# A nine-block weight ring, overlaid work buffers, and sample rows transposed from the column

**Profiler page.** The page is one execution under the profiler, slowest core; times in us unless marked ns, Lnnn a source line. Parts: engine busy times, 40 slices in busy tenths (PEclk is TensorE's granted clock), DMA queues, the critical chain, the costliest instruction groups (busy, mean ns, idle before and its releaser), DMA issues.

```text
span 1010.2 us, 13724 instructions; the slowest of 8 cores (1003.7 to 1010.2 us)
## 1 busy us (share of the span) xinstructions
PE 832.0 (82%) x5638; PEld 429.3 (42%) x5638; DVE 297.9 (29%) x594; ACT 241.3 (24%) x378; POOL 289.5 (29%) x456
## 2 busy tenths in 40 slices
PE   8799999999999999999989658666666666666664
PEld 6577666666666666666643112111111111111111
DVE  4741545454634164545434040000000000000012
ACT  4133344344424243445231011000000000000000
POOL 2235252625352425252520012222222222200001
PEclk9999999999999999999999989999999999999998
DMA  9999999999999999999999999999999999999997
GB/s 284 339 322 307 331 341 345 330 337 338 337 325 327 341 341 331 339 339 338 316 333 341 341 330 344 343 335 337 345 342 318 348 344 340 332 336 333 324 341 283
DMA packets 47662, 335.86 MB, mean 332 GB/s; under 512 B 5296, under 2 KB 6384, under 8 KB 8048
## 3 DMA queue, kind: packets, MB, share of 16 engines
q1 hardware_dynamic: 47312, 333.92, 98.0%
q10 hardware_dynamic: 288, 1.06, 0.4%
HBM read 329.90 MB, written 5.06 MB: 332 GB/s over the span
## 4 chain that ended last, share of the span: by engine, by line
PE 52%; DMA 43%; DVE 3%; SPq 1%; issue 1%; ACT 0%; DVEq 0%; ACTq 0%
DMA w_raw<-in_weights 43%; PE acc L681 24%; PE grp L692 8%; PE grp L693 7%; PE grp L694 7%; PE turned L713 2%; PE ssd L800 1%; PE ssd L770 1%; PE ssd L790 1%; DVE x L1083 1%; PE ssd L737 0%; DVE w_low L997 0%; SPq L589 0%; PE ssd L762 0%; DVE dt_steps L1027 0%
## 5 line engine op out<-in xcount | busy, mean ns | idle before, releaser
L681 PE MATMUL acc<-w_raw,x 128*36 128x512 f32 (+1 forms) x704 | 170.8, 601 | 91.2 <-DMA w_raw<-in_weights 86.8
L692 PE MATMUL grp<-x_pack,w_high 128*128 128x258 f32 x640 | 186.2, 291 | 1.8 <-DVE w_low L997 1.8
L693 PE MATMUL grp<-x_pack,w_high 128*128 128x258 f32 x640 | 182.3, 285 | 0.0
L694 PE MATMUL grp<-x_pack,w_low 128*128 128x258 f32 x640 | 180.4, 282 | 0.0
L1318 POOL TENSOR_TENSOR w_low<-w_raw,w_high 128x384 fp32r<-128x384 f32 x81 | 108.9, 1354 | 228.1 <-ACT w_high L848 228.1
L681 PE MATMUL acc<-w_raw,x_back 128*50 128x512 f32 x704 | 164.3, 601 | 0.0
L692 PEld LDWEIGHTS grp<-x_pack,w_high 128*128 128x128 f32 x640 | 120.7, 189 | 29.7 <-issue 24.8
L681 PE MATMUL acc<-w_raw,hidden 128*36 128x512 f32 x344 | 84.7, 599 | 47.4 <-DMA w_raw<-in_weights 47.4
L681 PEld LDWEIGHTS acc<-w_raw,x 128*36 128x36 f32 x704 | 34.5, 114 | 209.2 <-DMA w_raw<-in_weights 158.3
L694 PEld LDWEIGHTS grp<-x_pack,w_low 128*128 128x128 f32 x640 | 122.4, 191 | 0.0
L693 PEld LDWEIGHTS grp<-x_pack,w_high 128*128 128x128 f32 x640 | 121.6, 190 | 0.0
(11 more groups left out here) (210 smaller groups left out, 726.5 us busy)
## 6 DMA issues: line engine op xcount, KB each, us to landing
w_raw<-in_weights SPq DMA_DIRECT2D x306, 1024.0 KB, 15.6
w_raw<-in_weights SPq DMA_DIRECT2D x3, 768.0 KB, 23.3
state_s<-in_state SPq DMA_DIRECT2D x1, 2048.0 KB, 17.3
out_ssm_p<-state_p SPq DMA_DIRECT2D x1, 2048.0 KB, 22.4
out_ssm_s<-state_s SPq DMA_DIRECT2D x1, 2048.0 KB, 23.6
x_raw<-in_x ACTq DMA_DIRECT2D x2, 516.0 KB, 9.6
x_raw<-in_x SPq DMA_DIRECT2D x2, 516.0 KB, 11.2
w_raw<-in_weights SPq DMA_DIRECT2D x2, 512.0 KB, 13.8
```

Of the source, the lines that this page charges most:

```text
L681: ins = pe.matmul(acc_of(n)[at:at + slab_tokens(n), 0:cols], standing(kind, i, k), raw[:, place_of(s), j * cols:(j + 1) * cols], start=k < ...
L692: pe.matmul(out, whi[:, SPLITS[s] % HIGHS, c], x_pack[:, k, 0, :], start=first, stop=False)
L693: pe.matmul(out, whi[:, SPLITS[s] % HIGHS, c], x_pack[:, k, 1, :], start=False, stop=False)
L694: ins = pe.matmul(out, wlo[:, place_of(s), c], x_pack[:, k, 0, :], start=False, stop=last)
```

**Old kernel.**

- median of 3 runs: 1009.93 us (1009.82 to 1012.04)
- profiled execution, its own time: 1012.07 us
- its span (slowest core; all cores 1003.7 to 1010.2): 1010.2 us
- busy: PE, PEld, DVE, ACT, POOL: 832.0, 429.3, 297.9, 241.3, 289.5 us
- moved by DMA: 335.86 MB, mean 332 GB/s
- chain that ended last: PE 52%, DMA 43%, DVE 3%

**Task.**

```python
proj = x @ w_in
z, xbc, dt_raw, pool_in, gate_raw = jnp.split(proj, IN_SPLITS, axis=-1)
xbc, new_conv = causal_dwconv(xbc, s_conv, conv_w, conv_b)
xs, bm, cm = jnp.split(silu(xbc), ...)
y, new_ssm = ssd_scan(xs, dt, a, bm, cm, s_ssm)       # sample token: s = s*exp(dt a) + dt*x*B ; y = s.C
y = gated_rmsnorm(y + d_skip * xs, z, norm_w)
y_a = y @ w_br
y_b, new_pool = pool_mix(pool_in, s_pool, start_pos, w_pool, pool_scale)
g_a, g_b = jnp.split(jax.nn.sigmoid(gate_raw + b_gate), 2, axis=-1)
x1 = layer_norm(ALPHA * x + (g_a * y_a + g_b * y_b) @ w_out, ln1_g, ln1_b)
h, new_ffn = causal_dwconv(x1 @ w_up, s_ffn, fconv_w, fconv_b)
x2 = layer_norm(ALPHA * x1 + (silu(hg) * hv) @ w_down, ln2_g, ln2_b)
```

**Modification.** RING goes from 8 to 9. To make room, `c_step`, `window_a` and `window_b` lie where `x_dt_end` and the old diagonals lay, `c_in` lies on the dt buffers' end of the arena, `state_add` and `branch_b` are gone (`state_c` and `pooled` are used in their place), and GpSimd waits for what was there before. `sample_diagonals` goes; TensorE transposes the sample token's column, read with a stride of zero over 128 columns.

```diff
-RING = 8
+RING = 9
...
-    ("act", "decays_first", "end", 0), ("act", "decays_second", "end", 1), ("pool", "sample_diagonals", "end", 2), ("pe", "b_and_rows", "first", 0),
+    ("act", "decays_first", "end", 0), ("act", "decays_second", "end", 1), ("pe", "b_and_rows", "first", 0),
...
-        yb = sb("branch_b", [KT, N])
...
-        uc = sb("c_in", [2 * GT, CB])
...
         head_rhs = sb("dt_by_tile", [2, G * GT])
+        uc = sb("c_in", [2 * GT, CB])
         place[0] = at_dt
         xdt = sb("x_dt", [2, GT * P])
+        at_xde = place[0]
         xde = sb("x_dt_end", [2, GT * P])
-        diag = sb("diagonals", [2, P])
+        place[0] = at_xde
+        cstep = sb("c_step", [GT, R])
+        place[0] = at_xde
+        wa = sb("window_a", [GT, PU])
+        wb = sb("window_b", [GT, PU])
+        place[0] = at_xde + 4 * 2 * GT * P
         bc = sb("sample_rows", [2, P])
         dx = sb("sample_dx", [GT])
...
-        tm = sb("state_add", [GT, P])
-        place[0] = max(end, place[0])
         ty = sb("state_c", [GT, P])
...
             def b_and_rows(g):
                 b = bs[:, B_AT[g]]
-                pe.wait_ge(diag_ready, g + 1)
                 pe.wait_ge(cbm_ready, g + 1)
-                pe.matmul(ssd[:, 2 * P:4 * P], ones, diag.rearrange("p a n -> p (a n)"), start=True, stop=True
-                          ).then_inc(rows_mm, 1)
+
+                pe.transpose(ssd[:, 2 * P:3 * P], b[:, SEQ:T].to_broadcast([P, P]), ident)
+                pe.transpose(ssd[:, 3 * P:4 * P], cc[:, g, Q:R].to_broadcast([P, P]), ident)
...
-                    dve.tensor_tensor(yb[:, part], slab_out(n, 0, N), scale, ALU.mult).then_inc(slab_summed, 1)
+                    dve.tensor_tensor(pooled_all[:, part], slab_out(n, 0, N), scale, ALU.mult).then_inc(slab_summed, 1)
...
             def convolve_c(r):
...
+                pool.wait_ge(ch_ready, 1)
...
-            def sample_diagonals(g):
-                pool.wait_ge(b_ready, g // PER_B + 1)
-                pool.wait_ge(c_ready, 2)
-                at_least(pool, rows_mm, g)
-                pool.tensor_tensor(diag[:, 0], ident, bs[:, B_AT[g], SEQ:T].to_broadcast([P, P]), ALU.mult)
-                pool.tensor_tensor(diag[:, 1], ident, cc[:, g, Q:R].to_broadcast([P, P]), ALU.mult).then_inc(diag_ready, 1)
...
             def x_to_end_second(g):
                 x_to_end(g, 1)
+                groups[0] = g + 1
...
             def sample_state(g):
...
-                then(pool.tensor_tensor(tm, per_token(bc[:, 0], GT), per_tile(dx, P), ALU.mult))
-                then(pool.tensor_tensor(state[:, g], state[:, g], tm, ALU.add))
                 at_least(pool, red_done, g)
+                then(pool.tensor_tensor(ty, per_token(bc[:, 0], GT), per_tile(dx, P), ALU.mult))
+                then(pool.tensor_tensor(state[:, g], state[:, g], ty, ALU.add))
...
             def window_means(r):
                 part = pu[:, 4 * r:4 * r + 4]
                 wait_summed(pool, "pool", r)
+                pool.wait_ge(ch_ready, 1)
+                at_least(pool, st_mm, groups[0])
```

More of the change, by code:

```diff
@@ L500, in bass_hybrid_layer @@
                              "m_ready"))
-        xt_mm, xdt_ready, xde_ready, y_mm, y_read, diag_ready, rows_mm, bc_ready, st_mm, st_read = (
-            sem(n) for n in ("xt_mm", "xdt_ready", "xde_ready", "y_mm", "y_read", "diag_ready", "rows_mm", "bc_ready",
+        xt_mm, xdt_ready, xde_ready, y_mm, y_read, bc_ready, st_mm, st_read = (
+            sem(n) for n in ("xt_mm", "xdt_ready", "xde_ready", "y_mm", "y_read", "bc_ready",
                              "st_mm", "st_read"))
@@ L1187, in sum_slab @@
                     dve.tensor_tensor(mx[:, 0], slab_out(n, 0, N), gates[:, part], ALU.mult).then_inc(slab_summed, 1)
-                    then(dve.tensor_tensor(mx[:, 1], yb[:, part], gates[:, KT + 4 * r:KT + 4 * r + 4], ALU.mult))
+                    then(dve.tensor_tensor(mx[:, 1], pooled_all[:, part], gates[:, KT + 4 * r:KT + 4 * r + 4], ALU.mult))
                     dve.wait_ge(slab_summed, TURNS[n] + 1)
@@ L1303, in _ @@
         def _(pool):
-            count = [0]
+            count, groups = [0], [0]
             def mark(ins):
@@ L1445, in _ @@
             table = {"convolve_c": convolve_c, "steps": steps_of, "save_rows": save_rows,
-                     "sample_diagonals": sample_diagonals, "x_to_end_first": x_to_end_first, "x_to_end_second": x_to_end_second, "sample_state": sample_state,
+                     "x_to_end_first": x_to_end_first, "x_to_end_second": x_to_end_second, "sample_state": sample_state,
                      "window_means": window_means, "place_pool_rows": place_pool_rows,
```

**Effect.** Run time stayed within half a per cent, down by 0.44%.

The changed kernel takes 1006.44 us in the median of five runs; the kernel before took 1009.90 us in its five. The medians are 3.5 us apart. The ratio is 0.9956 (95% interval 0.9937 to 0.9975), 0.44% faster, which would be 4.4 us of 1009.9; its interval runs from 2.5 to 6.4 us and holds the distance of the medians. In the profiled executions the slowest core went from 1010.2 to 1005.3 us, and the mean of the eight cores from 1006.9 to 1002.0 us.

The account below looks back on a forecast made before the run. The prediction took the weight stream to bound the kernel nearly everywhere. Of 4.5 us idle DMA time it counted 3.5 us as won and nothing else: 1009.9 - 3.5 = 1006.4 us, range 1002.0 to 1010.5.

Parts of the forecast that it names:

- The stream is the bound: Nearly everywhere the weight stream limits the kernel; in the first half TensorE is busy all the time too, DMA share 0.96 to 0.98.
- Only idle time can be won back: In three first-half stretches the ninth block fills idle DMA time: 2.0, 1.0 and 1.5 us, 4.5 together, 3.5 counted.
- What is won stays won: Time gained in the first half is kept to the end, since the second half is bound by the stream alone.
- The other parts count for nothing: GpSimd's 16 dropped products are off the path; TensorE's cheaper sample rows save 1.7 us at most, counted as nothing.
- GpSimd's new wait: Laid-over buffers make GpSimd's window means wait for the last group's state products, which seem to be over by then.
- The rival's way to 1014 us: GpSimd's new waits delay low parts owed TensorE, 1 to 1.5 us at four window means and group turns; slower: 0.10.

**Why the prediction was right.**

The main cause of the outcome is the ninth block. It let the weight stream go on where it had run out of free blocks in the first half: by its rate against the 338 to 339 GB/s that it moves from 550 to 950 us, where it alone is the limit, the stream lost 6.7 us there before and 0.5 us after, and the median time fell by 3.5 us, from 1009.9 to 1006.4 us. A smaller part is likely to come from TensorE's cheaper sample rows: its last state product of the scan started 1.7 us earlier (528.5 against 530.2 us in the mean of the cores), and the first product of the norm behind it 5.0 us earlier (578.5 against 583.5 us). The 3.3 us in between are about one block's load (3.1 us).

Which part of the change did what was tested on a slower chip only. There, all of the change but the ninth block took 0.9998 of the time before (0.9989 to 1.0006). With TensorE's work made heavier, so that the stream had to wait for it, going from nine blocks back to eight raised the ratio to the kernel before from 1.0162 to 1.0204, about 4.3 us (2.0 to 6.6 us). On the faster chip the parts were not run singly, so how its gain divides between the block and TensorE's saving isn't shown.

Point by point:

- The stream is the bound, and in the first half both limits lie close together. Right. From 550 to 950 us the DMA share stays at 1.00 and the rate at 338 to 339 GB/s before and after. Up to 500 us TensorE is busy nearly all of the time in both kernels, and only before 550 us did the rates rise.
- Only idle time can be won back, 4.5 us by the shares of three stretches, and 3.5 us of it will be. The number came out, the account of it was only roughly right. That 3.5 us were met so closely is partly luck: the medians give 3.5 us, the ratio 4.4 us and the mean core 4.9 us. The largest gap, 75 to 125 us (323 and 327 GB/s in the mean of the cores, against 338 and 340 after), was read from the slowest core alone, which was also low from 50 to 75 us, where the other cores were not. The gap from 450 to 500 us, put at 1.5 us, gave 0.8 us (326 to 331 GB/s). By rate more was lost than by share, 6.7 us against 3.9 us in the mean of the cores; why the share stays near 1 at a lower rate isn't shown.
- What is won stays won. Right: the mean core is 4.9 us shorter, where 6.2 us were recovered and 0.9 us went to a stream that was slightly slower after 550 us. The medians of all runs differ by less, 3.5 us; the profiled execution before, at 1012.07 us, took longer than any of the five timed runs (1008.63 to 1012.04 us).
- The other parts count for nothing. Not shown, and for TensorE's saving of at most 1.7 us probably wrong. The reason given was that the stream is nearly busy in the first half anyway. But where the stream waits for a free block, it waits for TensorE, and a TensorE that is earlier frees the block earlier. From 50 to 550 us TensorE waited for no weight block in either kernel, and its work ended 1.7 us earlier after. One more block can put the stream at most one block, 3.1 us, further ahead of TensorE; the mean core gained 4.9 us. Without the ninth block the kernel stood at 0.9991 and 0.9998 of the time before, with intervals that hold 1, but on the slower chip, where the stream seldom waited for TensorE.
- GpSimd's new wait, before it makes the window means, for the state products will be over by then. Right: after the change GpSimd waits before its window sums only for the data from VectorE, 6.5 us in 3 times, the same as before. The rival's way to 1014 us, through low parts that come late, did not open: from 50 to 550 us TensorE waits for none.

What the prediction left out is how much its size hangs on the chip. The same change took 0.9990 of the time before (0.9977 to 1.0002) on a chip whose stream moves 335.4 instead of 338.1 GB/s. A stream 0.8% slower is the limit more of the time, and a kernel with eight blocks loses only 1.7 to 2.2 us there. This fits the rates; no run changed the stream's rate alone.

The Trainium skill, in "Perfetto Trace Analysis", Optimization Strategy, says that a gap that keeps coming back on the engine that should be saturated can mean too few buffers for the next tile. The traces agree: the DMA share from 450 to 500 us was 0.97 with eight blocks and 0.99 with nine, in the mean of the cores.

**What to carry to other kernels.**

Where two engines are nearly in balance, count what a deeper ring can win from the time in which the bound stream lies below its own best rate while it waits for free buffers, on all cores and by GB/s rather than by busy share. As long as the consumer never waits for the stream, one more block is worth its own load at most (3.1 us here; 3.3 to 3.5 us were measured with TensorE made heavier), however many gaps the stream shows; a gain beyond that has to come from a consumer that got faster. So a small saving on the consumer is not free to leave out of the sum just because the stream is nearly busy. Measure a gain of this kind on more than one chip: where the stream's rate was under one per cent lower, the gain was 0.10%, which isn't clear of none, and not 0.44%.

**What was unexpected of the hardware.**

The same program took 1006.4 us once and 1019.5 us on another occasion, where the kernel before took 1020.9 instead of 1009.9 us as well; that these were two chips is inferred from the times and from the rates that follow, since the chip of the first isn't known. Most of it is the weight stream: in the stretch that it alone limits it moved 338.1 GB/s for each core on one and 335.4 on the other, which over 336 MB is 8 of the 13 us. The share read 1.00 on both, so it can't show such a difference. The first 50 us account for another 0.8 us (306 against 301 GB/s), and some 4 us lie in parts that I have not followed. The Trainium skill, in "HBM Reference", Specifications (TRN2), puts the effective bandwidth for each core at about 358 GB/s; both chips stayed below it here.

The number of loads in flight did not change the stream's rate where it was the limit: on the slower chip it was 335.5, 334.9 and 335.4 GB/s with seven, eight and nine blocks in the ring.
